# A bias tile in a home of its own, one weight unit loaded raw, and another order of VectorE's last divisions

## The chip, the cores and the metric

The kernel runs on the 8 cores of one Trainium2 chip. Each core runs the same program on its own 256 of the 2048 prompt frames and 4 of the 32 sample frames; the cores don't exchange data. The metric is the device time in microseconds, which is that of the slowest core.

## The reference

One layer of a streaming encoder, in fp32. The parts that matter here:

```python
z = rmsnorm(x, g_mix) @ w_in                 # q, k, v and the convolution's input u
s = q @ k^T * HEAD_DIM**-0.5 + bias          # 8 heads; prompt: own chunk and 8 before it
o_attn = softmax(s) @ v                      # sample frames read cache_k, cache_v and new rows
o_conv = silu(layernorm(depthwise_conv31(glu(u))))
x = x + concat([o_attn, o_conv]) @ w_out
x = x + (silu(rmsnorm(x) @ w_gate) * (rmsnorm(x) @ w_up)) @ w_down
y = rmsnorm(x, g_final)
```

The sample's scores get a relative-position bias of their own, one row for each pair of head and frame and one column for each of 544 keys. On the chip it is the tile sbias, loaded from s_bias.

## The kernel before

All weights are cut into units of 128 by 1024 floats (512 KB), numbered in the order in which TensorE reads them: 0 to 7 the convolution's input (W_U), 8 to 11 V (W_V), 12 to 19 queries and keys of four head pairs (W_QK), 20 to 27 the output projection (W_OUT), then gate, up and down. Unit n lives in slot n % 5.

Each product is made in three passes of a reduced-precision type: high times high, high times low, low times high. So each unit is needed as a high half w_hi and a low half w_lo, which are made in one of two ways. A *raw* unit is loaded by SyncE into w_raw, ScalarE copies it to w_hi (`high`, L902), and VectorE or GpSimd subtracts (`lows`, L1200; w_lo lies where w_raw lies). A *cast* unit (10 to 24) is loaded by GpSimd straight into w_hi in the reduced type (`load_high`, L491), ScalarE or VectorE writes its negative to w_lo (`negate`, L909 and L1430), and a second DMA of GpSimd adds the raw unit onto that (`add_raw`, L499). No engine subtracts for a cast unit. Every load waits until the unit that had the slot has been used (unit_done).

Attention runs in 17 turns: 16 of a head and a half of the prompt's queries, and the sample's turn at place 15 (SAMPLE_TURN). In each turn TensorE scores (`score`), VectorE adds the bias and keeps the row's smallest negated value (`shift`, L1379), ScalarE takes the exponential, VectorE divides by the sum (`normalize`, L1384 and L1386), TensorE transposes (`turn`, L715), ScalarE copies the result, and TensorE weights V (`weigh`, L730). The 16 runs of query and key projections are put five runs ahead of the turns, in a loop over turns 0 to 10; turns 11 to 16 follow it, written out by hand. VectorE's work in the loop also holds `evacuate` (L1332) of a run, `pack_low` and, at turn 9 (LN_MEAN), `ln_centre(0)` and `ln_centre(1)` (L1400) of the convolution's layer norm.

`fill(FILL)` at L805 and L809 issues dummy matmuls (L802) into a bank that nobody reads. `take_high` and `take_low` (L1075, L1390) move a head pair's output out of o_psum; the third pair's low half at L1459 stands between the divisions of turns 14 and 15.

The tile sbias lies at the start of the room of a_lo, the low halves of the layer's input. That room is read by the projections up to the last run, unit 19. SyncE runs its queue in program order, and at L451:

```python
            send_k(3)
            sp.wait_ge(unit_done, W_OUT)
            sp.dma_start(sbias[:, :], s_bias).then_inc(cache_in[2], 16)
            loads(W_OUT + SLOTS, UNITS)
```

send_k(3) waits for VectorE's last evacuation. The sample's shift waits for cache_in[2] (L1370). VectorE too runs in program order, so what is behind that shift waits with it.

Of the kernel before, what the change touches and what calls it, by code (L numbers as in the profile page):

```python
# [23 lines left out]
P = 128  # L24
# [33 lines left out]
VT = 7  # L58
# [47 lines left out]
LOG_EXP, SIGMOID, SILU = "natural_log_exp_and_others", "sigmoid_and_others", "silu_and_others"  # L106
W_S = DEC

NEGATE_AT = {0: W_QK + 6, 1: W_QK + 7, 4: W_OUT, 5: W_OUT + 1, 8: W_OUT + 2}
DVE_NEGATES = W_OUT + 3  # L110
HIGHS_X1 = [(W_OUT + a, W_OUT + b) for a, b in ((5, 5), (5, 6), (6, 7), (7, 8), (8, 9), (9, 10), (10, 11), (11, 12))]

# [6 lines left out]


def cast(u):
    return CAST_FROM <= u < CAST_TO


def raw_count(u):
# [19 lines left out]
def build(nc, w_units, x_u, x_h, x_t, consts, band_bias, cache_kT, cache_v, s_bias, ck_part, cv_part,  # L145
          y_out, k_out, v_out, vs_out, u_out, us_out, ck_out, cv_out):
    ctx = ExitStack()
    with ctx:
        def sb(name, shape, dt=F32):
            return ctx.enter_context(nc.sbuf_tensor(name, shape, dt))  # L150
# [16 lines left out]
        def place(at, name, shape, dt=F32):  # L167
            t = nc.alloc_sbuf_tensor_at(name, shape, dt, offset=at[0])
            at[0] += -(-size(shape) // 32) * 32
            return t  # L170
# [17 lines left out]
        a_lo = place(at, "a_lo", [P, KD, NT], F32R)  # L188
        p_lo = place([start], "p_lo", [P, FF, W], F32R)
        at = [start]  # L190
        sbias = place(at, "sbias", [P, XKEYS])
        pTx = place(at, "pTx", [P, 5, P])
        sx = place(at, "sx", [P, P])
        pT_last = place(at, "pT_last", [P, 2, 6, OWN])
# [40 lines left out]
        v = place([start], "v", [P, VT, AW])  # L235
        xt_halo = place([start], "xt_halo", [P, 3, D])
        comb = sb("comb", [P, 2, 2, BAND])
        rstd = sb("rstd", [P, NT])
        rcol = sb("rcol", [P, VT])
        sumsq = sb("sumsq", [P, VT])  # L240
        start = region("probs_room", [P, 2, BAND])[0]
        probs = place([start], "probs", [P, 2, BAND])
        tmp = sb("tmp", [P, 3, NU])
# [5 lines left out]
        qx = sb("qx", [P, FT, XROWS])  # L249
        stats = sb("stats", [P, NTURN, 3])  # L250
        ssum = sb("ssum", [P, W])

        s_psum = [ctx.enter_context(nc.psum_tensor(f"s_psum{i}", [P, 1024], F32)) for i in range(2)]
        a_psum = ctx.enter_context(nc.psum_tensor("a_psum", [P, 1024], F32))
# [120 lines left out]
        def _(sp):  # L375
# [9 lines left out]
            def load_bias(h):  # L385

                for p in range(2):
                    if h >= 2:
                        sp.wait_ge(shifted, TURN_OF[2 * (h - 2) + p] + 1)
                    sp.dma_start(bias(h)[:, p, :], band_bias[h, :, p, :]).then_inc(bias_in[2 * (h % 2) + p], 16)  # L390
# [39 lines left out]
            sp.wait_ge(unit_done, W_V + 2)  # L430
            load_bias(0)
            load_bias(1)

            sp.wait_ge(v_ready, VT)
            sp.dma_start(v_out.rearrange("(t p) n -> p t n", p=P), v[:, 4:6, :]).then_inc(sent, 16)
# [5 lines left out]
            load_bias(4)  # L441
            send_k(2)
            load_bias(5)
            load_bias(6)

            sp.wait_ge(keys_done, 2 * FT)
# [1 line left out]
            load_last_bias()  # L448
            sp.dma_start(cache[:, FT:KD, 0:AW], cache_v).then_inc(cache_in[1], 16)
            send_k(3)  # L450
            sp.wait_ge(unit_done, W_OUT)  # L451
            sp.dma_start(sbias[:, :], s_bias).then_inc(cache_in[2], 16)
            loads(W_OUT + SLOTS, UNITS)
            for i in range(Y_DVE // Y_STEP):
                k0, k1 = Y_STEP * i, Y_STEP * (i + 1)
# [9 lines left out]
        def _(pool):  # L465
# [22 lines left out]
            def load_high(n):  # L488

                pool.wait_ge(unit_done, n - SLOTS + 1)  # L490
                pool.dma_start(w_hi[:, n % SLOTS, :], w_units[n]).then_inc(hi_landed[n % SLOTS], 16)  # L491

            def add_raw(n):

                if n < DVE_NEGATES:
                    pool.wait_ge(negated, n + 1 - CAST_FROM)
                else:
                    pool.wait_ge(negated_dve, n + 1 - DVE_NEGATES)
                pool.dma_start(w_lo[:, n % SLOTS, :], w_units[n],  # L499
                               accum_op=ALU.add).then_inc(lo_landed[n % SLOTS], 16)  # L500

            load_high(CAST_FROM)
            for n in range(CAST_FROM + 1, CAST_TO):
                load_high(n)
                add_raw(n - 1)

            def add_ln_squares(to, k, made, after):

# [5 lines left out]
            add_ln_squares(0, 1, 2, 0)  # L514
            add_ln_squares(2, 3, 4, 0)
            add_ln_squares(0, 2, 4, 2)
            add_raw(CAST_TO - 1)
            lows(CAST_TO, UNITS)
            for k in range(Y_DVE, KD):

# [5 lines left out]
        def _(pe):  # L526
# [273 lines left out]
            def fill(n):  # L800
                for i in range(n):
                    pe.matmul(bank(6)[:, 0:P], ones_d[:, :], ident[:, :], start=True, stop=True)  # L802
# [3 lines left out]
            score(12)  # L806
            score(13)
            turn(11)
            fill(FILL)  # L809
            score(14)  # L810
            turn(12)
            weigh(2, (1, 2, 3))
# [88 lines left out]
        def _(act):  # L901
# [189 lines left out]
            for t in range(THREE):  # L1091
                if t + AHEAD < RUNS:
                    pack_high(t + AHEAD)
                exponential(t + 1)
                copy_turned(t)
                if t >= 2 and pv_pair(t - 2) is not None:
                    take_high(pv_pair(t - 2))
                if t in NEGATE_AT:
                    negate(NEGATE_AT[t])
                if t == LN_MEAN:  # L1100
                    ln_square(0)
                    ln_square(1)
# [83 lines left out]
        def _(dve):  # L1186
# [246 lines left out]
            for t in range(THREE):  # L1433
                if t + AHEAD < RUNS:
                    evacuate(t + AHEAD)
                shift(t + 1)
                if t + AHEAD < RUNS:
                    pack_low(t + AHEAD)
                taps(tapped, min(tapped + TURN_TAPS, DVE_TAPS))
                tapped = min(tapped + TURN_TAPS, DVE_TAPS)  # L1440
                normalize(t + 1)
                if t >= 2 and pv_pair(t - 2) is not None:
                    take_low(pv_pair(t - 2))
                if t == LN_SUM:
                    ln_total()
                if t == LN_MEAN:
                    ln_centre(0)
                    ln_centre(1)
            shift(12)
            shift(13)  # L1450
            normalize(12)
# [4 lines left out]
            ln_centre(3)  # L1456
            shift(SAMPLE_TURN)
            normalize(14)
            take_low(2)  # L1459
            negate(W_OUT + 4)  # L1460
            shift(16)
            normalize(SAMPLE_TURN)
            normalize(16)
            dve.wait_ge(ln_root, 1)
            for k in range(FT):
# [187 lines left out]
```

## Time and profile before

| what | value |
|---|---|
| runs, median (lowest to highest) | 406.25 us (405.6 to 406.73), 3 runs |
| the profiled execution's own time | 404.25 us |
| span of its slowest core (3) | 402.4 us |
| spans of the cores 0 to 7 | 395.1, 401.8, 396.2, 402.4, 400.5, 400.4, 401.7, 393.6 us |
| TensorE busy on core 3 | 382.3 us, 95% |
| VectorE, ScalarE, GpSimd busy | 248.5, 222.9, 109.1 us |

Times in a profile are microseconds from the start of the core's span. The profiled execution is 1.85 us longer than the span of its slowest core, and 2.0 us shorter than the median of the runs. A row of a timeline has the start, the duration, engine, line, operation, output and inputs with sizes, and in brackets how long the engine had been idle before it and what ended that. In the chain of work that ended last, each piece is what released the next.

### The profile page before, as it was taken

To read this page: it belongs to the slowest core of one execution; us is meant where nothing else is said; L and a number is where in the kernel's file an instruction comes from. 1 tells how busy PE (TensorE), PEld (TensorE's weight loads), DVE (VectorE), ACT (ScalarE), POOL (GpSimd) and SP (SyncE) were. 2 spreads that over 40 slices of the span, in tenths; PEclk is the share of its full clock that TensorE was granted. 3 is DMA by queue.
4 is the path that set the end of the run, shared out by engine and by line. 5 is a ranking of instruction groups with operands and counts; after the bars stand their busy time and mean duration, and the time that the engine had idled before them with its cause. 6 is when DMAs were issued, how large, how long until landed. Compare 5 with 4: busy or idle time off the path is not lost.

```text
span 402.4 us, 7243 instructions; the slowest of 8 cores (393.6 to 402.4 us)
## 1 busy us (share of the span) xinstructions
PE 382.3 (95%) x2918; PEld 359.8 (89%) x2918; DVE 248.5 (62%) x474; ACT 222.9 (55%) x377; POOL 109.1 (27%) x78
## 2 busy tenths in 40 slices
PE   7899999999999999499998999999999999999992
PEld 6699877789888997379998999999999999999991
DVE  3688948988788969333867985444544454453522
ACT  3575279854676566372746555445455555444431
POOL 2000121211120112100005553444434443354422
PEclk9999999999999999879999999999999999999997
DMA  7896978974997789431745454545555646655612
GB/s 178 283 268 207 253 122 221 230 160 116 232 236 182 176 236 295 100 55 46 284 149 195 167 193 174 193 174 196 172 195 172 188 179 210 209 180 193 210 47 106
DMA packets 23656, 74.25 MB, mean 185 GB/s; under 512 B 3620, under 2 KB 4260, under 8 KB 23496
## 3 DMA queue, kind: packets, MB, share of 16 engines
q1 hardware_dynamic: 18728, 57.27, 44.7%
q0 software_dynamic: 4320, 15.73, 17.4%
q10 hardware_dynamic: 576, 0.80, 0.7%
q8 instruction: 23, 0.38, 0.4%
q14 instruction: 9, 0.07, 0.0%
HBM read 71.59 MB, written 2.45 MB: 184 GB/s over the span
## 4 chain that ended last, share of the span: by engine, by line
PE 78%; DMA 10%; ACT 3%; issue 3%; DVE 3%; POOL 1%; POOLq 0%; ACTq 0%; SPq 0%; DVEq 0%
PE s_psum L552 9%; PE s_psum L547 9%; PE s_psum L548 9%; PE a_psum L548 6%; PE a_psum L552 6%; PE a_psum L547 6%; DMA sbias<-s_bias 4%; DMA w_raw<-w_units 3%; PE r_psum L547 3%; PE r_psum L548 3%; DMA w_hi<-w_units 3%; PE r_psum L552 3%; PE o_psum L548 2%; PE o_psum L552 2%; PE o_psum L547 2%
## 5 line engine op out<-in xcount | busy, mean ns | idle before, releaser
L480 POOL TENSOR_TENSOR w_lo<-w_raw,w_hi 128x1024 fp32r<-128x1024 f32 x32 | 79.9, 2498 | 134.7 <-ACT w_hi L904 134.7
L904 ACT ACTIVATE w_hi<-w_raw 128x1024 fp32r<-128x1024 f32 x80 | 84.6, 1058 | 28.0 <-DMA w_raw<-w_units 27.6
L1200 DVE TENSOR_TENSOR w_lo<-w_raw,w_hi 128x1024 fp32r<-128x1024 f32 x49 | 61.3, 1252 | 32.9 <-ACT w_hi L904 32.8
L547 PE MATMUL s_psum<-f_hi,w_hi 128*128 128x260 f32 x168 | 41.4, 284 | 0.8 <-ACT w_hi L904 0.8
L548 PE MATMUL s_psum<-f_lo,w_hi 128*128 128x260 f32 x168 | 41.0, 282 | 0.0
L1247 DVE SCALAR_TENSOR_TENSOR y<-u,cst,y 128x256 f32<-128x256 f32 x80 | 33.8, 480 | 0.7
L499 POOL DMA_DIRECT2D w_lo<-w_units x15 | 13.9, 925 | 74.2 <-ACT w_lo L909 60.6
L547 PEld LDWEIGHTS s_psum<-f_hi,w_hi 128*128 128x128 f32 x168 | 31.6, 188 | 1.0 <-issue 1.0
L548 PEld LDWEIGHTS s_psum<-f_lo,w_hi 128*128 128x128 f32 x168 | 31.7, 188 | 0.0
L491 POOL DMA_DIRECT2D w_hi<-w_units x15 | 10.6, 707 | 68.8 <-PE a_psum L552 57.8
L1166 ACT ACTIVATE p_hi<-tmp 128x260 fp32r<-128x260 f32 x22 | 9.3, 422 | 33.6 <-DVE tmp L1520 33.6
L552 PE MATMUL s_psum<-f_hi,w_lo 128*128 128x260 f32 x168 | 23.7, 283 | 0.3 <-POOL w_lo L480 0.3
L552 PEld LDWEIGHTS s_psum<-f_hi,w_lo 128*128 128x128 f32 x168 | 21.5, 188 | 0.5 <-POOL w_lo L480 0.5
L548 PE MATMUL s_psum<-p_lo,w_hi 128*128 128x260 f32 x88 | 21.6, 283 | 0.0
L547 PE MATMUL a_psum<-f_hi,w_hi 128*128 128x260 f32 x88 | 21.5, 282 | 0.0
L547 PE MATMUL s_psum<-p_hi,w_hi 128*128 128x260 f32 x88 | 21.5, 281 | 0.0
L548 PE MATMUL a_psum<-f_lo,w_hi 128*128 128x260 f32 x88 | 21.5, 282 | 0.0
L547 PE MATMUL a_psum<-a_hi,w_hi 128*128 128x256 f32 (+3 forms) x80 | 21.4, 297 | 0.0
L548 PE MATMUL a_psum<-a_lo,w_hi 128*128 128x256 f32 (+3 forms) x80 | 20.8, 290 | 0.0
L1163 ACT ACTIVATE tmp<-tmp 128x260 f32<-128x260 f32 x22 | 9.2, 418 | 19.7 <-DVE tmp L1513 19.6
L909 ACT ACTIVATE w_lo<-w_hi 128x1024 fp32r<-128x1024 f32 x13 | 13.6, 1052 | 11.4 <-DMA w_hi<-w_units 11.3
L1048 ACT ACTIVATE kp<-kT 64x256 fp32r<-64x256 f32 x24 | 10.0, 415 | 15.1 <-DVE kT L1332 14.8
(328 smaller groups left out, 1082.8 us busy)
## 6 DMA issues: line engine op xcount, KB each, us to landing
w_raw<-w_units SPq DMA_DIRECT2D x80, 512.0 KB, 3.8
w_hi<-w_units POOLq DMA_DIRECT2D x15, 512.0 KB, 10.2
w_lo<-w_units POOLq DMA_DIRECT2D x15, 512.0 KB, 8.3
comb<-band_bias SPq DMA_DIRECT2D x14, 320.0 KB, 7.6
xh<-x_h SPq DMA_DIRECT2D x4, 482.0 KB, 5.8
xt_halo<-x_t SPq DMA_DIRECT2D x1, 1536.0 KB, 11.5
xu<-x_u SPq DMA_DIRECT2D x4, 318.0 KB, 7.5
cache<-cache_kT SPq DMA_DIRECT2D x1, 1024.0 KB, 8.7
```

The lines of the kernel that those rows point to most:

```text
L480: pool.tensor_tensor(w_lo[:, n % SLOTS, :], w_raw[:, n % SLOTS, :], w_hi[:, n % SLOTS, :].bitcast(F32), ALU.subtract).then_inc(lo_done["po ...
L491: pool.dma_start(w_hi[:, n % SLOTS, :], w_units[n]).then_inc(hi_landed[n % SLOTS], 16)
L499: pool.dma_start(w_lo[:, n % SLOTS, :], w_units[n], accum_op=ALU.add).then_inc(lo_landed[n % SLOTS], 16)
L547: pe.matmul(out, wh, hi(k), start=start and k == kts[0], stop=False)
L548: pe.matmul(out, wh, lo(k), start=False, stop=False)
L552: last = pe.matmul(out, wl, hi(k), start=False, stop=stop and k == kts[-1])
L904: act.activation(w_hi[:, n % SLOTS, :], w_raw[:, n % SLOTS, :], ACT.Copy).then_inc(hi_done, 1)
L909: act.activation(w_lo[:, n % SLOTS, :], w_hi[:, n % SLOTS, :].bitcast(F32), ACT.Copy, scale=-1.0).then_inc(negated, 1)
L1048: last = act.activation(kp[half(e), n % 2, e, c0:c1], kT[half(e), n % 2, c0:c1], ACT.Copy)
L1166: act.activation(p_hi[:, f, :], tmp[:, f % 3, 0:W], ACT.Copy).then_inc(phi, 1)
L1200: dve.tensor_tensor(w_lo[:, n % SLOTS, :], w_raw[:, n % SLOTS, :], w_hi[:, n % SLOTS, :].bitcast(F32), ALU.subtract).then_inc(lo_done["dve ...
L1247: dve.scalar_tensor_tensor(out=y[:, c, 0:OWN], in0=u[:, c, t:t + OWN], scalar=w, in1=y[:, c, 0:OWN], op0=ALU.mult, op1=ALU.add).then_inc(t ...
```

## The change

sbias gets a tile of its own, and its load moves up in SyncE's queue, behind the biases of heads 0 and 1. To make room, the small tile sumsq is put into ssum. Unit 22 (W_OUT + 2) becomes a raw unit: SyncE loads it between the bias loads of heads 5 and 6, ScalarE copies its high half at turn 8, where it negated before, and VectorE subtracts behind ln_centre(1) of turn 9. GpSimd's two DMAs for it go, and in GpSimd's queue add_raw(21) now stands behind load_high(23) instead of load_high(22). The second fill is halved. VectorE's order at the end of the turns changes: the negation of unit 24 and the sample's division come ahead of shift(16), and take_low(2) behind it.

```diff
-NEGATE_AT = {0: W_QK + 6, 1: W_QK + 7, 4: W_OUT, 5: W_OUT + 1, 8: W_OUT + 2}
+NEGATE_AT = {0: W_QK + 6, 1: W_QK + 7, 4: W_OUT, 5: W_OUT + 1}
+RAW = (W_OUT + 2,)
 def cast(u):
-    return CAST_FROM <= u < CAST_TO
+    return CAST_FROM <= u < CAST_TO and u not in RAW
@@ tiles
-        sbias = place(at, "sbias", [P, XKEYS])        # was first in the room of a_lo
+        sbias = sb("sbias", [P, XKEYS])
-        sumsq = sb("sumsq", [P, VT])
+        sumsq = ssum[:, 0:VT]
@@ SyncE
             load_bias(0)
             load_bias(1)
+            sp.dma_start(sbias[:, :], s_bias).then_inc(cache_in[2], 16)
...
             load_bias(5)
+            load(W_OUT + 2)
             load_bias(6)
...
             send_k(3)
-            sp.wait_ge(unit_done, W_OUT)
-            sp.dma_start(sbias[:, :], s_bias).then_inc(cache_in[2], 16)
             loads(W_OUT + SLOTS, UNITS)
@@ GpSimd
-            load_high(CAST_FROM)
-            for n in range(CAST_FROM + 1, CAST_TO):
+            casts = [n for n in range(CAST_FROM, CAST_TO) if cast(n)]
+            load_high(casts[0])
+            for before, n in zip(casts, casts[1:]):
                 load_high(n)
-                add_raw(n - 1)
+                add_raw(before)
...
-            add_raw(CAST_TO - 1)
+            add_raw(casts[-1])
@@ TensorE, ahead of score(14)
             turn(11)
-            fill(FILL)
+            fill(FILL // 2)
@@ ScalarE, loop over turns
                     negate(NEGATE_AT[t])
+                if t == 8:
+                    highs(W_OUT + 2, W_OUT + 3)
@@ VectorE
                 if t == LN_MEAN:
                     ln_centre(0)
                     ln_centre(1)
+                    lows(W_OUT + 2, W_OUT + 3)
...
             shift(SAMPLE_TURN)
             normalize(14)
+            negate(W_OUT + 4)
+            normalize(SAMPLE_TURN)
+            shift(16)
             take_low(2)
-            negate(W_OUT + 4)
-            shift(16)
-            normalize(SAMPLE_TURN)
             normalize(16)
```

## Rows read from the trace of the kernel before

**Rows 1.** The page, part 4: shares of the chain by line.
```profile
PE s_psum L552 9%; PE s_psum L547 9%; PE s_psum L548 9%; PE a_psum L548 6%; PE a_psum L552 6%; PE a_psum L547 6%; DMA sbias<-s_bias 4%; DMA w_raw<-w_units 3%; PE r_psum L547 3%; PE r_psum L548 3%; DMA w_hi<-w_units 3%; PE r_psum L552 3%; PE o_psum L548 2%; PE o_psum L552 2%; PE o_psum L547 2%
```
**Rows 2.** The chain in order of time, core 3: start, duration, piece.
```profile
151.58 0.46 DVE kT L1332
...
152.45 14.67 DMA sbias<-s_bias
```
**Rows 3.** Timeline of VectorE, core 3.
```profile
157.68 0.69 DVE L1430 TENSOR_SCALAR w_lo<-w_hi 128x1024 fp32r<-128x1024 f32 x1 [0.45 <-DMA w_hi<-w_units]
...
160.51 0.75 DVE L1400 TENSOR_TENSOR y<-y,r_psum 128x260 f32<-128x260 f32 x2
167.28 0.72 DVE L1379 CUSTOM_DVE_ANT_0 kT<-a_psum,sbias 128x544 f32<-128x544 f32 x1 [6.03 <-DMA sbias<-s_bias]
```
**Rows 4.** Timeline of TensorE, core 3.
```profile
153.80 0.41 PE L692 MATMUL a_psum<-kp,q_hi 128*128 128x384 f32 x1 [0.49 <-DVE kp L1347]
...
157.09 0.44 PE L692 MATMUL s_psum<-kp,q_hi 128*128 128x384 f32 x1 [0.28 <-ACT pT L1070]
...
160.75 0.24 PE L706 MATMUL a_psum<-kx,qx 128*32 128x32 f32 x8
...
168.73 1.33 PE L715 MATMUL s_psum<-ident,probs 128*128 128x128 f32 x5 [5.24 <-DVE probs L1386]
...
178.66 0.39 PE L547 MATMUL r_psum<-oa_hi,w_hi 128*128 128x260 f32 x1
```
**Rows 5.** Spans of the cores, with the mean granted clock.
```profile
core 5: 400.4 us, clock 0.991
...
core 7: 393.6 us, clock 0.994
```
**Rows 6.** Timeline of VectorE, core 5.
```profile
164.13 0.72 DVE L1379 CUSTOM_DVE_ANT_0 kT<-a_psum,sbias 128x544 f32<-128x544 f32 x1 [3.35 <-DMA sbias<-s_bias]
```
**Rows 7.** Timeline of VectorE, core 7.
```profile
159.19 0.72 DVE L1379 CUSTOM_DVE_ANT_0 kT<-a_psum,sbias 128x544 f32<-128x544 f32 x1 [0.35 <-PE a_psum L706]
...
161.60 0.42 DVE L1390 TENSOR_TENSOR oa_lo<-o_psum,oa_hi 128x256 fp32r<-128x256 f32 x1 [1.00 <-ACT oa_hi L1075]
```
**Rows 8.** Timeline of TensorE: two rows of core 7, one of core 5.
```profile
164.03 0.77 PE L715 MATMUL a_psum<-ident,kT 128*128 128x128 f32 x5 [1.43 <-DVE kT L1386]
...
169.94 0.39 PE L547 MATMUL r_psum<-oa_hi,w_hi 128*128 128x260 f32 x1
...
175.33 0.39 PE L547 MATMUL r_psum<-oa_hi,w_hi 128*128 128x260 f32 x1
```
**Rows 9.** Timeline of SyncE, core 3: the loads of the heads' biases.
```profile
63.88 2.10 SPq L390 DMA_DIRECT2D comb<-band_bias  x4
...
133.04 4.74 SPq L390 DMA_DIRECT2D comb<-band_bias  x3
```
**Rows 10.** Timeline of GpSimd, core 3: load_high(22), add_raw(22), load_high(24), add_raw(24).
```profile
132.24 0.54 POOL L491 DMA_DIRECT2D w_hi<-w_units  x1 [4.62 <-PE a_psum L552]
...
147.34 0.92 POOL L499 DMA_DIRECT2D w_lo<-w_units  x1
151.57 0.54 POOL L491 DMA_DIRECT2D w_hi<-w_units  x1 [3.31 <-PE a_psum L552]
...
170.52 1.13 POOL L499 DMA_DIRECT2D w_lo<-w_units  x1 [7.11 <-DVE w_lo L1430]
```
**Rows 11.** Timeline of ScalarE, core 3: the negation of unit 22.
```profile
144.25 1.05 ACT L909 ACTIVATE w_lo<-w_hi 128x1024 fp32r<-128x1024 f32 x1
```
**Rows 12.** The page, part 5: busy us, mean ns of one, idle before.
```profile
L1200 DVE TENSOR_TENSOR w_lo<-w_raw,w_hi 128x1024 fp32r<-128x1024 f32 x49 | 61.3, 1252 | 32.9 <-ACT w_hi L904 32.8
```
**Rows 13.** Tile w_lo, 90 to 200 us, core 3: its DMAs.
```profile
DMA to landing us min/median/max: 5.7/8.3/13.5
```
**Rows 14.** Stretches of core 3: length, busy PE, PEld, DVE, ACT, POOL, PEclk, DMA.
```profile
168.70:170.00 1.30, 1.27 (x6) 1.27 (x7) 0.81 (x2) 0.46 (x3) 0.00 (x0) 0.50 0.00 0
```
**Rows 15.** Tile w_hi, 90 to 200 us, core 3: its DMAs.
```profile
DMA to landing us min/median/max: 6.4/9.9/12.4
```

## The prediction

> **What bounds the kernel now.** I read the shares of the chain that ended last, then the spans of the cores, then that chain in order of time, then each engine's instructions in order of time around the one wait that stood out. TensorE is busy for 95% of the span, and nearly all of the chain is matmuls. The exception is one transfer, sbias, with 4% of it [rows 1]. The reader should see in the chain how it got there: VectorE's last evacuation of a projection ends at 152.04, SyncE then copies K out and issues sbias at 152.45, and the load takes 14.67 us [rows 2]. VectorE has finished everything ahead of the sample's shift at 161.25, and stands for 6.03 us until sbias is there, at 167.28 [rows 3]. TensorE has scored the sample at 160.99; after the next turns' work it waits 5.24 us for the division queued behind that shift [rows 4].
>
> The metric is the slowest core, so the wait must be read on more than one. Core 3 (402.4 us) waits 6.03, core 5 (400.4) waits 3.35, and core 7 (393.6) waits for no DMA at all: its shift follows the scores after 0.35 [rows 3, 5, 6, 7]. Core 7 is thus a picture of what the others look like without the wait. From the start of the sample's shift to the first matmul of the output projection (W_OUT) it takes 169.94 - 159.19 = 10.75; core 3 takes 178.66 - 167.28 = 11.38, core 5 175.33 - 164.13 = 11.20 [rows 3, 4, 6, 7, 8]. From that matmul to the end of the span core 3 needs 223.7, core 7 223.7, core 5 225.1 [rows 4, 5, 8]. That rest is paced by TensorE, whose reads free the weight slots, so what is saved ahead of it reaches the end whole.
>
> **The change part by part.** *sbias early.* It is issued behind the biases of heads 0 and 1, at about 66 us instead of 152, because it has a home that nobody else uses [rows 9]. Its 14.67 us [rows 2] then lie under some 95 us of other work, against a need at 161. Gain: the wait, -6.03 on core 3 and -3.35 on core 5. If that cover went, the old wait would be back. The 272 KB now compete with the weights of the Q/K units near 66 us; I cost this at 0, since TensorE waits for no weights there, and at most at 1.5, an estimate: 272 KB at the page's mean of 184 GB/s, if all of it hit one transfer that TensorE waits for. sumsq in ssum costs 0: the squares' sums are read long before ssum is written.
>
> *Unit 22 raw.* Two DMAs from GpSimd and ScalarE's negation go. One raw DMA on SyncE comes in, between the bias loads of heads 5 and 6. The first of those go out from 133.04 [rows 9], when unit 17 has freed the slot (GpSimd's load of unit 22, behind the same release, went out at 132.24 [rows 10]), so it holds nothing up. ScalarE's copy of the same tile size takes the place of its negation at 144.25, 1.05 us [rows 11]; by then the load is 10 us old. New is the subtraction on VectorE, one L1200, 1.25 us [rows 12]. It stands behind the two ln_centre of turn 9, so just ahead of the evacuation at 151.58 [rows 2], and everything behind it queues: K's evacuation, ScalarE's kp copies, VectorE's low halves, the scores of turn 12. TensorE already waits 0.49 there, at 153.80 [rows 4], so there is no cover and the delay goes through. Part is absorbed later: VectorE waits 0.45 for unit 23's high half [rows 3]. The scores of the sample end at 160.99 [rows 4], and 1.15 later now (1.25 less the 0.1 by which VectorE's instructions overlap), 162.1; VectorE gets there at 161.25 + 1.25 - 0.45 = 162.05. So the sample's shift starts at 162.1 where it could have started at 161.25: +0.85. The bounds are 0 (hidden) and +1.25.
>
> *add_raw(21) moves.* GpSimd's queue has it behind load_high(23), which waits for unit 18: 147.3 instead of 132.8. It takes the time slot of unit 22's low DMA [rows 10], lands by 161 even with the longest landing of 13.5 [rows 13], and the output projection doesn't start before 173. Cost 0.
>
> *VectorE's order at the end.* On core 7 VectorE waits 1.00 us for take_high(2) before take_low(2), the negation of unit 24 and shift(16) [rows 7]. Now the negation (0.68) fills that hole, the sample's division follows, then shift(16), and take_low comes when its source is long there. By the durations of the rows shift(16) starts 0.5 earlier behind the sample's shift, and exponential, division, transpose and the sample's weighting follow it. I take -0.55; bounds 0 and -1.0, the length of that wait.
>
> *Clock.* After 5.24 us idle core 3's transposes run at a granted clock of 0.50, the 1.2 GHz level [rows 4, 14]: five take 1.33 us, on core 7 after 1.43 idle 0.77 [rows 4, 8]. Without the wait core 3 should look like core 7: 11.38 - 10.75 = -0.63; core 5 -0.45.
>
> *fill(2) instead of fill(4).* Half of the dummy matmuls ahead of the scores of turn 14 go. TensorE already stands 0.28 between them and those scores, whose start is set by ScalarE's copy [rows 4]; so 0.
>
> **The sum.** Core 3: -6.03 + 0.85 - 0.55 - 0.63 = -6.35, span 396.0. Core 5: -3.35 + 0.85 - 0.55 - 0.45 = -3.5, span 396.9. Core 7 gets none of the wait: 393.6 + 0.3 = 393.9. The slowest is now one like core 5, and the chip gains 402.4 - 396.9 = 5.5. The profiled execution took 404.25, so by its own measure it becomes 398.75. The median of the runs is 406.25, 2.0 above it; taking the gain from there gives 400.8, my prediction. If those 2.0 are more of the same wait, the result is nearer 399.
>
> **The rivals.**
> *1. The wait moves to another transfer.* negate(24) now stands ahead of the sample's division and shift(16). Its data are issued at 151.57 [rows 10] and VectorE wants them at about 163.5. The landings of this kind are 9.9 in the middle, 12.4 at worst [rows 15]; at worst 164.0, a wait of 0.5. sbias itself took 14.7, which would be 166.2, a wait of 2.7: gain 2.8, time 403.4. The traffic has only lost sbias, which speaks against it. 13%.
> The page SBUF — State Buffer of the Trainium skill (section SBUF: two separate sides) says that VectorE's two-port operations lock GpSimd out, so that it can't write descriptors. On core 3 GpSimd's issue of unit 24's low half, beside VectorE's work, took 1.13 against 0.92 for unit 22's [rows 10], which agrees only in direction. Were the new subtraction such a lock, that issue would slip to 152.8 and the wait become at worst 1.7; the sum would be 4.3 to 5.5 instead of 5.5.
> *2. The clock falls for another reason.* TensorE's wait ahead of the scores of turn 12 grows from 0.49 to about 1.7 us, and half of the fills are gone. Core 7 kept its speed through 1.43 idle [rows 8], core 3 didn't through 5.24 [rows 4]. If the clock fell there, the transposes and scores of turns 12 to 14 on the path would each take up to 0.6 longer: about +2.5, gain 3.0, time 403.3. 9%.
> The page TensorE: Matmul & The Clock Gate (Part 1: The HAM clock gate) says that the clock depends on how busy TensorE has been of late, with 1.2 and 2.4 GHz as the only levels; it would side with this rival more than the sum does.
> *3. Nothing is gained.* The wait comes back whole on another transfer, such as V's cache, needed at about 168: 406. 3%.
> *4. Slower: the negation of unit 24 in front of the turns.* Before, a late landing would have hit it only after 169.5. Each us past 163.5 now holds up the divisions. It decides above 163.5 + 5.5 = 169.0, a landing of 17.4 us where the worst is 12.4 [rows 10, 15]. At 20 us the time is 408.9. With the 1.25 us on VectorE in full, 4%.
>
> **How the numbers follow.** My forecast holds 71%, the rivals 13, 9, 3 and 4. The low end, 398.2, is the full gain with 2.6 more, for the case that the slower executions carry more of this wait; the high end, 403.5, takes in rivals 1 and 2. About 0.3% (1.2 us) is what a measurement of this kernel tells from no change: faster 0.93, same 0.03, slower 0.04.
>
> **What would show it.** sbias off the chain, no core waiting for it, and the spread of the cores' spans (393.6 to 402.4) down to some 3 us. One L1200 near 151.6 on VectorE, and about 1.7 us idle on TensorE before the scores of turn 12. The sample's shift at about 162.1 on core 3, with TensorE as releaser; shift to output projection 10.2 us; no granted clock of 0.50 between 163 and 175. I am wrong if negate(24) shows a wait for w_hi of over 1 us, if the low clock is still there, or if the slowest core's stretch from the first W_OUT matmul to the end is longer than 225.

## The result and the profile after

The changed kernel takes 400.6 us (median of 4 runs, 400.42 to 401.93), the kernel before 405.93 us beside it (4 runs, 404.93 to 406.73). The ratio is 0.988, 95% interval 0.9856 to 0.9903. The forecast was 400.8. The profiled execution took 400.45 us. The spans of its cores 0 to 7 are 397.1, 397.2, 395.8, 397.1, 398.3, 397.9, 396.5 and 395.8 us; they lie within 2.5 us, where before they lay within 8.8 [rows 5]. Some executions are slower at a lower granted clock on several cores and are left out of the medians and ranges below (one of e6, of 439.42 us, among them), but the chip of the last four runs ran every kernel so, the kernel before included, and its times stand beside no others.

The page of the changed kernel, part 4, the shares of the chain by line:

```profile
PE s_psum L554 9%; PE s_psum L549 9%; PE s_psum L550 9%; PE a_psum L550 6%; PE a_psum L554 6%; PE a_psum L549 6%; DMA w_hi<-w_units 3%; DMA w_raw<-w_units 3%; PE r_psum L549 3%; PE r_psum L550 3%; PE r_psum L554 3%; PE o_psum L550 2%; PE o_psum L554 2%; PE o_psum L549 2%; PE o_psum L732 2%
```

sbias is gone from it [rows 1]. The load now goes out at 66.2 and takes 14.0 us, where it took 14.67 at 152 [rows 2]; nobody waits for it. The tile sbias, core 3:

```profile
L434 SPq DMA_DIRECT2D sbias<-s_bias x1: 1336/1336/1336, 66.2 to 66.2; - x1
...
DMA to landing us min/median/max: 14.0/14.0/14.0
```

VectorE, core 3, the rows that answer to [rows 3], with the new subtraction (L1204) ahead of the evacuation (L1336), and the new order behind the sample's shift:

```profile
150.45 0.75 DVE L1404 TENSOR_TENSOR y<-y,r_psum 128x260 f32<-128x260 f32 x2
151.12 1.22 DVE L1204 TENSOR_TENSOR w_lo<-w_raw,w_hi 128x1024 fp32r<-128x1024 f32 x1
152.26 0.45 DVE L1336 TENSOR_TENSOR kT<-a_psum,rstd 128x288 f32<-128x288 f32 x1
...
157.83 0.69 DVE L1434 TENSOR_SCALAR w_lo<-w_hi 128x1024 fp32r<-128x1024 f32 x1
...
161.74 0.72 DVE L1383 CUSTOM_DVE_ANT_0 kT<-a_psum,sbias 128x544 f32<-128x544 f32 x1 [0.34 <-PE a_psum L708]
...
163.05 1.23 DVE L1434 TENSOR_SCALAR w_lo<-w_hi 128x1024 fp32r<-128x1024 f32 x1
...
164.81 0.82 DVE L1383 CUSTOM_DVE_ANT_0 probs<-s_psum,comb 128x640 f32<-128x640 f32 x1
```

The shift at 161.74 has TensorE as releaser where it had the load of sbias. The two rows of the negation, units 23 and 24, are the same instruction: 0.69 us and 1.23 us. GpSimd of the same core tells them apart. Its add (L514) starts at 162.81, and the second negation starts 0.24 later and ends 0.55 after it:

```profile
162.81 0.92 POOL L514 TENSOR_TENSOR tmp<-tmp 128x260 f32<-128x260 f32 x1
```

The same add in the kernel before, core 3, at a time when VectorE stood idle:

```profile
162.67 0.74 POOL L512 TENSOR_TENSOR tmp<-tmp 128x260 f32<-128x260 f32 x1
```

TensorE, core 3, which answers to [rows 4]:

```profile
154.48 0.41 PE L694 MATMUL a_psum<-kp,q_hi 128*128 128x384 f32 x1 [1.62 <-DVE kp L1351]
...
167.43 0.76 PE L717 MATMUL s_psum<-ident,probs 128*128 128x128 f32 x5 [1.72 <-DVE probs L1390]
168.13 1.08 PE L748 MATMUL r_psum<-cache,pTx 128*32 128x128 f32 x32
...
172.21 0.39 PE L549 MATMUL r_psum<-oa_hi,w_hi 128*128 128x260 f32 x1
```

The wait of 5.24 us is 1.72, and the five transposes behind it take 0.76 instead of 1.33. The one ahead of turn 12's scores has grown from 0.49 to 1.62.

To compare kernels and cores I cut this part of each core at three instructions: **A** from the start of turn 9's pair of ln_centre (150.45 above) to the start of the sample's shift (161.74), **B** from there to the first matmul of W_OUT (172.21), **C** from there to the end of the span. A holds the subtraction and the wait for sbias, B the end of the turns.

| kernel | A, cores 0 to 7 | B, cores 0 to 7 | C, mean |
|---|---|---|---|
| before | 11.13, 15.53, 12.23, 16.37, 12.94, 13.16, 15.92, 10.15 | 10.26, 11.90, 10.26, 11.38, 11.76, 11.20, 11.04, 10.75 | 224.0 |
| changed | 11.29 to 11.30 on all | 10.46 to 10.48 on all | 224.8 |

The first row holds a trap. Cores 0 and 2 waited 1.32 and 2.41 us for sbias, kept the full clock, and have the shortest B, 10.26. On them VectorE waited only 0.51 for ScalarE ahead of take_low(2), where core 7, which didn't wait for sbias, waited 1.00 [rows 7]. So the wait for sbias hid 0.49 of a later wait, and in the old order that comes back when it goes.

### The profile page after: what moved, and what is told of

Read it like the earlier page. It is cut to its first block, busy times and chain, and to the rows that moved or that the text cites. A ratio compares the mean times of both kernels' runs of the same rounds, so it can differ in the third digit from the quotient of the medians.

```text
span 398.3 us, 7235 instructions; the slowest of 8 cores (395.8 to 398.3 us)
## 1 busy us (share of the span) xinstructions
PE 379.3 (95%) x2914; PEld 358.3 (90%) x2914; DVE 251.5 (63%) x475; ACT 223.6 (56%) x377; POOL 106.5 (27%) x76
## 4 chain that ended last, share of the span: by engine, by line
PE 79%; DMA 7%; DVE 4%; ACT 4%; issue 4%; POOL 1%; POOLq 0%; ACTq 0%
PE s_psum L554 9%; PE s_psum L549 9%; PE s_psum L550 9%; PE a_psum L550 6%; PE a_psum L554 6%; PE a_psum L549 6%; DMA w_hi<-w_units 3%; DMA w_raw<-w_units 3%; PE r_psum L549 3%; PE r_psum L550 3%; PE r_psum L554 3%; PE o_psum L550 2%; PE o_psum L554 2%; PE o_psum L549 2%; PE o_psum L732 2%
## 5 line engine op out<-in xcount | busy, mean ns | idle before, releaser
L481 POOL TENSOR_TENSOR w_lo<-w_raw,w_hi 128x1024 fp32r<-128x1024 f32 x32 | 79.0, 2470 | 137.7 <-ACT w_hi L906 137.7
L906 ACT ACTIVATE w_hi<-w_raw 128x1024 fp32r<-128x1024 f32 x81 | 85.7, 1058 | 30.9 <-DMA w_raw<-w_units 30.0
L1204 DVE TENSOR_TENSOR w_lo<-w_raw,w_hi 128x1024 fp32r<-128x1024 f32 x50 | 63.3, 1267 | 34.1 <-ACT w_hi L906 34.1
L500 POOL DMA_DIRECT2D w_lo<-w_units x14 | 12.7, 910 | 65.8 <-ACT w_lo L911 57.6
L492 POOL DMA_DIRECT2D w_hi<-w_units x14 | 9.3, 662 | 73.4 <-PE a_psum L554 56.8
L911 ACT ACTIVATE w_lo<-w_hi 128x1024 fp32r<-128x1024 f32 x12 | 12.6, 1054 | 10.6 <-DMA w_hi<-w_units 10.6
```

What stands on the lines that cost most here:

```text
L481: pool.tensor_tensor(w_lo[:, n % SLOTS, :], w_raw[:, n % SLOTS, :], w_hi[:, n % SLOTS, :].bitcast(F32), ALU.subtract).then_inc(lo_done["po ...
L500: pool.dma_start(w_lo[:, n % SLOTS, :], w_units[n], accum_op=ALU.add).then_inc(lo_landed[n % SLOTS], 16)
L906: act.activation(w_hi[:, n % SLOTS, :], w_raw[:, n % SLOTS, :], ACT.Copy).then_inc(hi_done, 1)
L911: act.activation(w_lo[:, n % SLOTS, :], w_hi[:, n % SLOTS, :].bitcast(F32), ACT.Copy, scale=-1.0).then_inc(negated, 1)
L1204: dve.tensor_tensor(w_lo[:, n % SLOTS, :], w_raw[:, n % SLOTS, :], w_hi[:, n % SLOTS, :].bitcast(F32), ALU.subtract).then_inc(lo_done["dve ...
```

## The experiments

Each edit is told against the kernel that it starts from. The runs e1 to e4 shared a chip (before: 405.76 us), the next four (e10, e5, e6, e9) another (406.13), the last four a third.

**e1_sbias_only** is the kernel before with sbias's part of the change alone (sumsq in ssum goes with it).

```diff
-        sbias = place(at, "sbias", [P, XKEYS])
+        sbias = sb("sbias", [P, XKEYS])
...
-        sumsq = sb("sumsq", [P, VT])
...
+        sumsq = ssum[:, 0:VT]
...
             load_bias(1)
+            sp.dma_start(sbias[:, :], s_bias).then_inc(cache_in[2], 16)
...
-            sp.wait_ge(unit_done, W_OUT)
-            sp.dma_start(sbias[:, :], s_bias).then_inc(cache_in[2], 16)
```

> The kernel before with one part of the change alone: sbias in a tile of its own (sumsq in ssum) and loaded behind the biases of heads 0 and 1. Theory (the gain is the wait for sbias; the other parts cost 0.85 and give back 0.3 to 0.5): no core waits for a DMA ahead of the sample's shift; from the start of the turn-9 ln_centre pair to that shift 10.15 to 10.5 us on every core (11.30 in the changed kernel), from the shift to the first output-projection matmul 10.75, no low clock; the time is 6 below the kernel before, some 0.7 below the changed kernel. Rival (most of the gain comes from unit 22 or from the new order): a gain under 3 us, and a wait of over 1 us on another transfer ahead of the sample's shift.

Measured: 400.73 us (399.55 to 401.14), ratio 0.989 (0.9862 to 0.9918). So the move of sbias alone brings, within the noise, all that the whole change brings; the 0.7 below the changed kernel that was expected didn't come. A is 10.15 to 10.17 on seven cores and 10.68 on core 1, which waited 0.86 for unit 23's high half. But B is 10.74 or 10.75 only on cores 5, 6 and 7, and 12.09 to 12.32 on cores 0 to 4. TensorE of core 0 and then of core 5 shows why. With no wait for sbias left, the same weighting of the sample's values takes 1.93 us on one and 1.08 on the other:

```profile
165.85 0.77 PE L714 MATMUL a_psum<-ident,kT 128*128 128x128 f32 x5 [1.42 <-DVE kT L1385]
166.98 1.06 PE L714 MATMUL s_psum<-ident,probs 128*128 128x128 f32 x5 [0.36 <-DVE probs L1385]
167.97 1.93 PE L745 MATMUL r_psum<-cache,pTx 128*32 128x128 f32 x32
```

```profile
166.40 1.08 PE L745 MATMUL r_psum<-cache,pTx 128*32 128x128 f32 x32
```

The stretch of core 0, with the columns of [rows 14], has a granted clock of 0.72, so part of it was at the 1.2 GHz level:

```profile
166.00:169.00 3.00, 2.64 (x30) 1.96 (x33) 2.13 (x6) 2.38 (x8) 0.00 (x0) 0.72 0.85 130
```

**e2_unit22_cast** is the changed kernel with unit 22 cast again, as before.

```diff
-RAW = (W_OUT + 2,)
+RAW = ()
-NEGATE_AT = {0: W_QK + 6, 1: W_QK + 7, 4: W_OUT, 5: W_OUT + 1}
+NEGATE_AT = {0: W_QK + 6, 1: W_QK + 7, 4: W_OUT, 5: W_OUT + 1, 8: W_OUT + 2}
...
-            load(W_OUT + 2)
...
-                if t == 8:
-                    highs(W_OUT + 2, W_OUT + 3)
...
-                    lows(W_OUT + 2, W_OUT + 3)
```

> The changed kernel with unit 22 as a cast unit again (negated by ScalarE at turn 8, no subtraction on VectorE). Theory (the subtraction goes through as a delay): the first stretch falls from 11.30 to 10.15 to 10.6 us, with up to 0.45 of wait for unit 23's high half, the second stays at 10.48; 0.7 to 1.1 faster than the changed kernel. Rival (the raw unit takes load off the DMA queues, which pays for the subtraction): unit 23 and unit 24 land later, VectorE waits for them, and the time is equal or longer.

Measured: 398.87 us (398.2 to 399.64), ratio 0.9849 (0.9817 to 0.9881). A is 10.15 to 10.17 on all cores, 1.13 to 1.15 less than in the changed kernel; B is 10.47 or 10.48, on core 6, where VectorE waited 0.16 for w_hi, 10.64. So the raw unit costs its 1.15 us in full. Nothing absorbs it, as the wait for unit 23 that was to do so isn't there on most cores. The medians differ by 1.7, more than A explains; they come from two chips.

**e3_old_order** is the changed kernel with VectorE's old order.

```diff
             normalize(14)
+            take_low(2)
             negate(W_OUT + 4)
-            normalize(SAMPLE_TURN)
             shift(16)
-            take_low(2)
+            normalize(SAMPLE_TURN)
             normalize(16)
```

> The changed kernel with VectorE's old order behind the sample's shift (division of turn 14, take_low, negation of unit 24, shift 16, division of the sample, division 16). Theory: the stretch from the sample's shift to the first output-projection matmul is 10.75 us, as on core 7 before, against 10.48; 0.27 longer, which the timed runs can hardly show. Rival (by my prediction's sum the order is worth 0.55): 11.0 us.

Measured: 401.5 us (400.61 to 401.79), ratio 0.991 (0.9883 to 0.9936). A is 11.29 to 11.31. B is 10.74 or 10.75 on cores 1, 3 and 5, and 12.24 to 12.28 on the five others: the two levels of e1 again, here with unit 22 raw. Two stretches of core 0 and TensorE's row in them:

```profile
166.00:169.00 3.00, 1.22 (x10) 0.90 (x10) 2.55 (x9) 2.48 (x7) 1.13 (x1) 1.00 0.31 36
169.00:172.00 3.00, 3.00 (x46) 1.95 (x46) 0.95 (x3) 2.20 (x4) 0.00 (x0) 0.53 0.79 147
```

```profile
167.46 0.77 PE L717 MATMUL a_psum<-ident,kT 128*128 128x128 f32 x5 [1.42 <-DVE kT L1390]
...
169.31 1.94 PE L748 MATMUL r_psum<-cache,pTx 128*32 128x128 f32 x32
```

TensorE is busy for 1.22 of 3 us, and then its clock is 0.53. So the 0.27 that was expected holds on three cores, and on five it is 1.8. The times, 401.5 and 400.6, don't resolve it.

**e4_sbias_late** is the changed kernel with sbias in its own tile, but loaded where it was.

```diff
-            sp.dma_start(sbias[:, :], s_bias).then_inc(cache_in[2], 16)
...
             send_k(3)
+            sp.wait_ge(unit_done, W_OUT)
+            sp.dma_start(sbias[:, :], s_bias).then_inc(cache_in[2], 16)
```

> The changed kernel with the load of sbias at its old place in SyncE's queue, behind the last K output, but still in its own tile. Theory: the wait is back on every core, since the load is issued 1.15 us later than before (about 153.5): 2 to 7 us of idle VectorE ahead of the sample's shift, the low clock on the cores with the long waits, time 404 to 407. Rival (the raw unit thinned the traffic so that sbias lands in time): waits under 1.5 us, time 401 to 402.

Measured: 403.07 us (401.64 to 405.45), ratio 0.9937 (0.991 to 0.9964). That is less than the 404 to 407 expected, and above the rival's 402. Seven cores wait for sbias, 1.40 to 4.97 us, in the profiled execution of 405.45, and one not at all. The worst and one other, VectorE of core 1 and of core 0:

```profile
167.56 0.72 DVE L1384 CUSTOM_DVE_ANT_0 kT<-a_psum,sbias 128x544 f32<-128x544 f32 x1 [4.97 <-DMA sbias<-s_bias]
```

```profile
164.02 0.72 DVE L1384 CUSTOM_DVE_ANT_0 kT<-a_psum,sbias 128x544 f32<-128x544 f32 x1 [1.70 <-DMA sbias<-s_bias]
...
165.33 0.68 DVE L1435 TENSOR_SCALAR w_lo<-w_hi 128x1024 fp32r<-128x1024 f32 x1
```

On the six cores that waited 1.40 to 2.04, B is 9.92 or 9.93, so 0.55 shorter than in the changed kernel, and the negation takes 0.68 or 0.69: GpSimd's add was over by then. On core 5, which didn't wait, B is 10.47 and the negation 1.23. On core 1 B is 11.00: after the long wait its clock is 0.50 from 169 to 175, in the new order too.

**e10_old_order_filled** is e3 with more work for TensorE ahead of the sample's transposes: the column mean of squares is made four times.

```diff
+            for _ in range(3):
+                column_mean(bank(7)[:, 0:W], ones_c, ln_squares(0))
             column_mean(bank(7)[:, 0:W], ones_c, ln_squares(0)).then_inc(ln_var, 1)
```

> The changed kernel with VectorE's old order, and TensorE makes the column mean of the squares four times over instead of once (the same value into the same bank), which fills 1.3 of the 1.42 us that it waits ahead of the transpose of the sample's shares. Theory (the 1.5 us that five of eight cores lost in e1 and in e3 is the clock, which falls because of the waits of the old order): 10.75 us from the sample's shift to the output projection on all eight cores, granted clock 1.00 in every stretch from 160 to 175, time about 0.3 above the changed kernel. Rival (the 1.5 us is something else of the old order): some cores again at 12.25.

Measured: 400.46 us (400.07 to 400.89), ratio 0.9862 (0.9845 to 0.9878). B is 10.74 or 10.75 on all eight cores. The same two stretches of core 0, and TensorE's rows:

```profile
166.00:169.00 3.00, 2.53 (x16) 1.73 (x15) 2.56 (x9) 2.48 (x7) 1.13 (x1) 1.00 0.17 12
169.00:172.00 3.00, 3.00 (x55) 1.82 (x53) 0.92 (x3) 2.34 (x4) 0.00 (x0) 1.00 0.88 171
```

```profile
165.40 1.92 PE L756 MATMUL r_psum<-tmp,ones_c 128*128 128x260 f32 x8
167.43 0.77 PE L717 MATMUL a_psum<-ident,kT 128*128 128x128 f32 x5
...
169.25 1.08 PE L748 MATMUL r_psum<-cache,pTx 128*32 128x128 f32 x32
```

The busy time in the first stretch goes from 1.22 to 2.53, the clock of the second from 0.53 to 1.00, and the weighting from 1.94 to 1.08. Useless work in a wait that is there anyway takes 1.5 us off five cores. It shows that the clock is the cause of B's second level. The time agrees: the interval of the ratio lies below that of e3.

**e5_low_in_hole** is the changed kernel with the subtraction of unit 22 at the end of turn 8.

```diff
                 if t == LN_MEAN:
...
-                    lows(W_OUT + 2, W_OUT + 3)
...
+                if t == LN_MEAN - 1:
+                    lows(W_OUT + 2, W_OUT + 3)
```

> The changed kernel with VectorE's subtraction for unit 22 one turn earlier, at the end of turn 8, where VectorE stands idle for 2.4 us ahead of the evacuation of the last query run. Theory (the subtraction costs its place, not its work): the hole takes it, the stretch from the turn-9 ln_centre pair to the sample's shift is 10.15 to 10.6 us instead of 11.30, the next one stays at 10.48, and the time is 1.0 to 1.5 below the changed kernel. Rival (raw unit 22 costs by its traffic, since e2 was 1.7 faster and the place explains only 1.15): at most 0.5 faster than the changed kernel although the first stretch is short.

Measured: 400.04 us (399.45 to 400.18), ratio 0.9848 (0.9832 to 0.9864). A is 10.14 to 10.16 on six cores, so the place does hide the subtraction. On cores 0 and 5 it is 10.55 and 10.88, and core 5 is the slowest with 397.8. VectorE there:

```profile
144.36 1.23 DVE L1204 TENSOR_TENSOR w_lo<-w_raw,w_hi 128x1024 fp32r<-128x1024 f32 x1 [1.23 <-ACT w_hi L906]
...
157.31 0.69 DVE L1434 TENSOR_SCALAR w_lo<-w_hi 128x1024 fp32r<-128x1024 f32 x1 [1.05 <-DMA w_hi<-w_units]
```

Being early, VectorE meets a load that is late, 1.05 us for unit 23's high half. B is then 12.35 on that core, with a granted clock of 0.76 from 165 to 170, though the order is the new one. Here the late unit had put a wait of 0.46 us ahead of the one of 1.72, with 0.76 us of work between. TensorE, core 5:

```profile
164.33 0.76 PE L717 MATMUL a_psum<-ident,kT 128*128 128x128 f32 x5 [0.46 <-DVE kT L1390]
...
166.81 0.77 PE L717 MATMUL s_psum<-ident,probs 128*128 128x128 f32 x5 [1.72 <-DVE probs L1390]
167.50 1.91 PE L748 MATMUL r_psum<-cache,pTx 128*32 128x128 f32 x32
```

The metric keeps only a part of what six cores gained: the median is 0.6 below the changed kernel where 1.0 to 1.5 was expected, and the intervals overlap.

**e6_negate_behind** is the changed kernel with the negation of unit 24 behind shift(16).

```diff
             normalize(14)
-            negate(W_OUT + 4)
             normalize(SAMPLE_TURN)
             shift(16)
+            negate(W_OUT + 4)
             take_low(2)
```

> The changed kernel with the negation of unit 24 two places later: behind shift 16 instead of ahead of the sample's division. Theory (negation beside GpSimd's sum of squares takes 1.23 us instead of 0.68, and that 0.55 stands ahead of shift 16): the negation takes 0.68, shift 16 starts 0.4 earlier, and the stretch from the sample's shift to the first output-projection matmul is 10.15 us against 10.48. Rival (the divisions take over the collision, or ScalarE's exponential sets the end anyway): 10.4 or more.

Measured: 400.76 us (400.51 to 402.36), ratio 0.988 (0.9849 to 0.991). B is 10.23 or 10.24 on all cores, 0.24 less than in the changed kernel; the time doesn't resolve that. VectorE, core 3:

```profile
162.64 0.73 DVE L1383 CUSTOM_DVE_ANT_0 kT<-a_psum,sbias 128x544 f32<-128x544 f32 x1 [0.36 <-PE a_psum L708]
...
164.76 0.16 DVE L1388 RECIPROCAL stats<-stats 128x1 f32<-128x1 f32 x1 [0.73 <-ACT kT L1056]
...
165.38 0.82 DVE L1383 CUSTOM_DVE_ANT_0 probs<-s_psum,comb 128x640 f32<-128x640 f32 x1
166.12 0.69 DVE L1434 TENSOR_SCALAR w_lo<-w_hi 128x1024 fp32r<-128x1024 f32 x1
```

The sample's division now waits 0.73 for ScalarE's exponential, and the negation, away from GpSimd's add, takes 0.69. B was expected at 10.15. From the sample's shift to shift(16) it is 165.38 - 162.64 = 2.74; in the changed kernel 164.81 - 161.74 = 3.07.

**e9_cast_negate_behind** is e2 and e6 together.

> The changed kernel with unit 22 as a cast unit and the negation of unit 24 behind shift 16. Theory (both effects add up): first stretch 10.15, second 10.15, 1.5 below the changed kernel in the stretches, time about 398.5 to 399. Rival (what is saved is given back by the weight loads after the output projection starts): the stretch from its first matmul to the end grows from 224.0 to 225.5 by as much, time above 399.5.

Measured: 399.01 us (398.39 to 399.32), ratio 0.9828 (0.9809 to 0.9847), which lies below the changed kernel's whole interval. A is 10.14 to 10.17, B 10.23 or 10.24 on all cores, the spans 394.3 to 396.5. In the stretches both gains add; that e9 is faster than e2 the times don't show.

**e8_no_fill, e11_changed_again, e12_cast_again, e13_cast_negate_again** ran together: the changed kernel without its fills, and repeats of the changed kernel, e2 and e9.

```diff
             turn(10)
-            fill(FILL)
...
             turn(11)
-            fill(FILL // 2)
```

> The changed kernel without either of its fills of dummy matmuls (before the scores of turns 12 and 14). They write a bank that nobody reads, so the result is the same. Theory (my rival 2, that TensorE's longer wait ahead of turn 12 brings the clock down, is held off by the fills): TensorE stands 2.7 us ahead of turn 12 and 1.4 ahead of turn 14, and on some cores the granted clock falls to 0.50 between 155 and 170, with up to 2 us more from the turn-9 ln_centre pair to the output projection. Rival (the fills do nothing here): 11.30 and 10.48 us on every core, time equal to the changed kernel.

> The changed kernel once more, on the chip and in the rounds of the others of this group, so that they can be compared with it and not only with the kernel before. Expected: 400.6, stretches 11.30 and 10.48.

> e2 once more (unit 22 cast). Theory: the subtraction on VectorE costs 1.15 us in its stretch; 1.2 below the changed kernel in the same rounds. Rival (e2's 1.7 was chance between groups of runs): under 0.5.

> e9 once more (unit 22 cast, negation of unit 24 behind shift 16). Theory: 0.24 below e12, so 1.4 below the changed kernel, about 399.2. Rival (gains past the first are eaten by the weight loads at the start of the output projection): no difference from e12.

Measured: 426.45, 424.53, 423.85 and 423.41 us, and 429.65 for the kernel before. No ratio is formed. The changed kernel, e2's and e9's stand in the order that their A and B give, 0.7 and 0.4 us apart, where 1.2 and 0.2 were expected. The stretches A and B can still be read where their own clock was full. The changed kernel has A of 11.29 to 11.31 on seven cores and 12.07 on one. Without the fills it has 11.3 on two cores and 12.03 to 13.68 on six. e12 and e13, which have the fills, have A of 10.15 to 10.17 on 15 of their 16 cores and 10.29 on one that waited 0.48 for unit 23. B of e13 is 10.23 to 10.25. B of e12 is 10.46 to 10.48 on six cores, 10.64 on one, and 12.29 on the one that waited 0.48, core 2: there TensorE waited 0.23 and then 1.72, and lost the clock as on core 5 of e5. TensorE of core 6 without the fills, then with them (e11):

```profile
159.33 0.42 PE L694 MATMUL a_psum<-kp,q_hi 128*128 128x384 f32 x1 [2.52 <-DVE kp L1349]
...
162.90 0.69 PE L694 MATMUL s_psum<-kp,q_hi 128*128 128x384 f32 x1 [0.80 <-ACT pT L1070]
```

```profile
157.91 1.06 PE L804 MATMUL o_psum<-ident,ones_d 128*128 128x128 f32 x8
160.59 0.42 PE L694 MATMUL a_psum<-kp,q_hi 128*128 128x384 f32 x1 [1.62 <-DVE kp L1351]
...
163.89 0.44 PE L694 MATMUL s_psum<-kp,q_hi 128*128 128x384 f32 x1 [0.74 <-ACT pT L1072]
```

The stretch of core 6 without the fills, in which its clock is at the 1.2 GHz level, and the one of e11 that holds the same scores:

```profile
162.00:165.00 3.00, 2.21 (x10) 2.10 (x9) 1.95 (x4) 1.51 (x3) 1.32 (x2) 0.50 0.66 222
```

```profile
162.00:165.00 3.00, 2.26 (x19) 2.07 (x18) 2.56 (x8) 2.32 (x5) 0.07 (x1) 1.00 1.05 301
```

So the fills, eight dummy matmuls and four, help to hold the clock over the 1.62 us wait that the new subtraction made: it fell ahead of the sample's shift on six cores of eight without them and on one of eight with them. That was seen on this chip alone, and the two fills were not taken out one by one.

## Why the prediction was right or wrong

**The wait for sbias: right.** It is gone on all eight cores, and nothing took its place in front of the sample's shift. e1 gives its price in the metric, 405.76 - 400.73 = 5.0 us, practically the whole gain. The rest of the change nearly cancels: 1.15 lost in A, 1.6 to 1.85 gained in B on five cores and 0.27 on three. The competition near 66 us cost nothing that shows: A starts between 149.0 and 151.0 before and between 149.5 and 151.0 in the changed kernel. In e1 it starts up to 151.9, so up to 0.9 on a core isn't excluded.

**The subtraction: 1.15 where +0.85 was forecast.** TensorE's wait ahead of turn 12's scores is 1.62 against "about 1.7". A is 11.30 on every core, against 10.15 on core 7 before, and e2 gives the 1.15 back. The term is the 0.45 that a wait for unit 23 was to absorb. That wait was there on two cores in eight, core 3 among them, and I used the 0.85 of core 3 for core 5 as well. Counted from where VectorE stood ready for the sample's shift, core 3 loses 11.30 - (16.37 - 6.03) = 0.96, but core 5 loses 11.30 - (13.16 - 3.35) = 1.49: the 1.15, and the 0.35 for which the shift waits for TensorE's scores, which had lain inside the wait for sbias.

**"Without the wait core 3 should look like core 7": this step fails.** The term -0.63 on core 3, -0.45 on core 5, was to come with the wait's end alone. I read core 7's B of 10.75 as what the old order gives once the wait is away. e1 and e3 take the wait away and keep the old order, and five cores in eight need 12.1 to 12.3. Core 7 was one of those that kept the clock. In the old order TensorE stands 1.42 us, does 0.77 us of transposes and stands again 0.36, and what follows often runs at the 1.2 GHz level, though no 5.24 us of idleness is near. e10 fills the wait and all eight are at 10.75. What keeps the clock in the changed kernel is the new order: it makes one wait of 1.72, and the clock was 1.00 on all eight cores. It needs the long wait gone as well, as core 1 of e4 shows with B of 11.00. So the end of the wait alone was not worth -0.63 on core 3: in e1 its B is 12.31, where it was 11.38. The order brought the clock back, and there it is worth 1.5 us on five cores, which the sum had nowhere.

The page TensorE: Matmul & The Clock Gate of the Trainium skill (Part 1: The HAM clock gate) says that recent activity of TensorE sets the clock, at 1.2 or 2.4 GHz. The pair e3 and e10 agrees with it: 1.22 and 2.53 us busy in the stretch before, then 0.53 and 1.00.

**The new order: -0.27 in its own part, where -0.55 was forecast.** The term had the right sign and half the size. B is 10.48, against 10.75 in the old order at full clock. The step put the negation, 0.68 us, into the hole of 1.00 that core 7 had [rows 7], and didn't look at GpSimd there. In its new place it starts 0.24 us into GpSimd's add and takes 1.23. e4 moves it past that add by accident, and B is 9.93; e6 moves it behind shift(16), and B is 10.24, so -0.51, limited by the 0.73 us wait for the exponential. The add ends at 162.81 + 0.92 = 163.73, the negation at 163.05 + 1.23 = 164.28, and from 163.73 it is 0.55, somewhat less than the 0.68 of the negation alone. The add, too, took longer than its 0.74 in the kernel before: it had started 0.23 into a division of VectorE (162.58, 0.55). The page SBUF — State Buffer of the Trainium skill (section SBUF: two separate sides) has the pair of ports that VectorE and GpSimd share as an exclusive lock, which the first to start holds for its whole instruction. The rows agree roughly: the add and the negation each end 0.13 or 0.14 us earlier than their own length behind the end of the one that had started first. The prediction weighed this lock only as VectorE holding up GpSimd; what cost time here is the other direction.

**After W_OUT: 0.8 given back, and open.** C was to stay as it was. In the mean it is 224.8 against 224.0. On the slowest core it is 225.48, past the 225 that the prediction had named as a sign of being wrong; that mark was set below the 225.07 that its own sum used for core 5. The loss is not one wait. About half of it, 0.4 in the mean, lies behind the start of TensorE's last matmuls, from which it is 8.10 us to the end of the span against 7.69. Core 0, which lost most (224.96 against 223.42), before and changed:

```profile
387.56 0.71 PE L897 MATMUL s_psum<-tmp,ones_d 128*128 128x260 f32 x2 [0.54 <-ACT tmp L1176]
```

```profile
388.64 0.71 PE L899 MATMUL s_psum<-tmp,ones_d 128*128 128x260 f32 x2 [0.54 <-ACT tmp L1180]
```

To the end of the span, 395.1 and 397.1, that is 7.54 and 8.46. Another part is on core 4, the slowest: TensorE's output projection stood 1.10 us at 188.58, just after ScalarE had copied the high half of a raw unit, and ScalarE had waited for its load. ScalarE, core 4:

```profile
187.32 1.06 ACT L906 ACTIVATE w_hi<-w_raw 128x1024 fp32r<-128x1024 f32 x1 [2.83 <-DMA w_raw<-w_units]
```

Before, the cores reached W_OUT at times up to 9 us apart; now within 2 us. That they hinder one another is a guess; no run was made to stagger them. In e2 and e9, which reach it within 1.3 us, C is 224.3 and 224.4, which speaks against it.

**The sum.** Per core it was 396.9 for the slowest; it is 398.3, core 4: 151.04 + 11.30 + 10.48 + 225.48. So the span was 1.4 us too low, against core 5's forecast: 0.64 in A (1.49 for 0.85), 0.28 in B (10.48 for 11.20 - 0.55 - 0.45 = 10.20), 0.41 in C (225.48 for 225.07) and 0.07 from where A starts. The time still came out at 400.6 against 400.8 by luck. From the slowest span to the time I had put 1.85 + 2.0 = 3.85 us, the 2.0 because the profiled execution of before lay that far under its median; it is 400.6 - 398.3 = 2.3. Two errors of 1.4 and 1.6 us cancelled. The 2.0 were never an offset of the time from the span: in the 18 executions of before that ran beside e1 to e10 the time is 1.83 to 2.02 above the slowest core's span, and that span is 404.0 in the median, where the profiled one had 402.4. So the core that sets the metric usually took longer than the core 3 that was priced. I had named this reading, that the 2.0 are more of the same wait, with "nearer 399"; those executions have no traces, so the wait itself is not shown. e4 fits it, with a single wait of 4.97 us in an execution of 405.45 where the median is 403.07.

**The rivals.** The wait on unit 24's high half (1) and its slower form (4) did not come: no core of the changed kernel waited for w_hi. The clock ahead of turn 12 (2) held; e8 and e11 suggest, on another chip, that this was near and hung on the fills. Rival 3 is refuted by the result.

**The best version tested** is e9: sbias early, the new order with the negation last, and unit 22 left cast, at 0.983 of the kernel before; over e2 it has the stretches on its side, not the times.

## What to carry to other kernels

A wait that is removed is worth what TensorE can do in its place: price the stretch behind it from all cores and not from the one that has no wait, since the clock may have been kept there by luck. A wait can also hide a later one, which then comes back. Where TensorE must wait in pieces, fill one of them with dummy matmuls, as e10 did, or gather them, as the new order did. When an instruction of VectorE is moved into a hole, look at what GpSimd does in that same hole; and when work is moved onto the engine that feeds TensorE, count it in full unless every core shows the slack.

## What was not expected of the hardware

- The negation of 128 x 1024 takes 0.68 us alone and 1.23 beside GpSimd's add of 128 x 260. Where the add is over by then, B is 0.55 shorter (e4). The add before that one, at 159.40 for 0.97 us, does the same to a division, in A of both kernels. Two divisions of VectorE, core 3 of the changed kernel, the first beside that add:

```profile
159.60 1.12 DVE L1390 TENSOR_SCALAR probs<-probs,stats 128x640 f32<-128x640 f32 x1
...
162.58 0.55 DVE L1390 TENSOR_SCALAR probs<-probs,stats 128x640 f32<-128x640 f32 x1
```

- Waits of TensorE of 1.42 and 0.36 us with 0.77 us of work between them lose the full clock on five cores in eight (e1, e3), a single one of 1.72 us on none of the changed kernel's. With 0.46 or 0.23 us of waiting just ahead of it, the 1.72 lost it as well, on core 5 of e5 and core 2 of e12, though not on core 0 of e5. The loss is 1.3 to 1.9 us over the next matmuls.
- The load of sbias, 272 KB, took 14.0 us at 66 us and 14.67 at 152: in both places many times what its bytes would need alone at the page's mean of 184 GB/s (272 KB / 184 GB/s = 1.5 us, an estimate).
